# Two-block transformer on one core: seven quarter products in the down-projections of the convolutional feed-forward layers, and a new division of the weights' low parts

### What does this kernel compute?

```python
def sq_relu_mlp(h, w1, w2):
    a = jax.nn.relu(h @ w1)
    return (a * a) @ w2
...
D_FF_2 = 2816
...
def conv_ffn(h, w_up, conv_w, conv_b, w_down):
    seq = h.shape[1]
    u = h @ w_up
    up = jnp.pad(u, ((0, 0), (CONV_W - 1, 0), (0, 0)))
    u = sum(up[:, j:j + seq] * conv_w[j] for j in range(CONV_W)) + conv_b
    a, b = u[..., :D_FF_2], u[..., D_FF_2:]
    return (jax.nn.silu(a) * b) @ w_down
```

### Which lines change?

The first two blocks (8 chunks each) of both convolutional layers become SevenStages; the last block (6 chunks) stays. The products' sums are kept by token in acc; in the first of the two layers TensorE transposes them into the banks ahead of the last block's down-units, in the second VectorE adds the last block's output to them. The code that all SevenStages share moves from Mlp to a base class, Sevens. In all ten SevenStages VectorE now makes both halves of the low parts of the products with an even number (0, 2, 4, 6: those with summed weights) and GpSimd both halves of the others (1, 3, 5). In the convolutional layers ScalarE makes the high part of product 2's weights ahead of the last sums of rows. The loops over the blocks are written out, and a load of tables (ret_tables) moves to the last block of the first convolutional layer. In the diff PAIR_HIGH and PAIR_LOW are the orders in which the rows' parts are made in the convolutional layers.

```diff
+        def seven_stage(ups, down, t):
+
+            def quarter(k, n):
+
+                return down[:, t * DC + k * KS:t * DC + (k + 1) * KS, n * T:(n + 1) * T]
+            quarters = [Slab(KS, units, lambda i, n=n: [(0, T, quarter(1, n))], across=True) for n, units in ((0, 14), (1, 0))]
+            stages.append(SevenStage(stages[-1], ups + quarters, sum(st.SEVEN for st in stages), t, quarter))
...
-            up = kpn(f_w_up_2[l])
-
-            def blocks(n, first, size):
...
-            full = FF2C // DC
-            return [(blocks(full, 0, DC), 0, DC), (blocks(1, full * DC, FF2C - full * DC), full * DC, FF2C - full * DC)]
+            up, down = kpn(f_w_up_2[l]), kpn(f_w_down_2[l])
+            first = FULL * DC
+            size = FF2C - first
...
+            sevens = [seven_stage(pairs(t * DC, DC), down, t) for t in range(FULL)]
...
-        def w_low_at(st, p):
-            return w_low, SevenStage.PRODUCTS * st.number + p + 1
+        def w_low_at(st, p, h):
+            if p % 2 == 0:
+                return even_low, 8 * st.number + p + h + 1
+            return odd_low, 6 * st.number + p + h
...
-        nth_high, nth_low = ({x: n for n, x in enumerate(order)} for order in (ROWS_HIGH, ROWS_LOW))
+        PAIR_HIGH = ([("a11", 0)] + [x for k in range(1, KS) for x in (("s3", k - 1), ("a11", k))] + [("s3", KS - 1), ("raw", 0)]
+                     + [x for k in range(1, KS) for x in (("s1", k - 1), ("s2", k - 1), ("s4", k - 1), ("raw", k))]
+                     + [("s1", KS - 1), ("s2", KS - 1), ("s4", KS - 1)])
+        PAIR_LOW = ([x for k in range(KS) for x in (("a11", k), ("s3", k))]
+                    + [x for k in range(KS) for x in (("raw", k), ("s1", k), ("s2", k), ("s4", k))])
...
                     for h in range(2):
-                        if h == 0:
-                            pe.wait_ge(*w_low_at(st, p))
-                        else:
-                            pe.wait_ge(lo_split, st.split(p))
...
-                                    pe.wait_ge(*self.x_low.at(self.rows_ready(p, k) if p < 2 else 6 * KS - 1, t))
+                                    pe.wait_ge(*self.x_low.at(self.rows_ready(p, k), t))
...
+            def high_weights(self, act, st, p, h):
+
+                r = st.place(p, h)
+                act.wait_ge(*seven_in(st, p, h))
+                act.wait_ge(unit_done, st.free(p, h))
+                act.copy(w_hi[r][:], seven_raw(st, p)[:, h * 2 * T:(h + 1) * 2 * T]).then_inc(w_high, 1)
+
+            def low_weights(self, dve, st, p, h):
+
+                r = st.place(p, h)
+                dve.wait_ge(*w_high_at(st, p, h))
+                dve.tensor_tensor(w_lo[r][:], seven_raw(st, p)[:, h * 2 * T:(h + 1) * 2 * T], w_hi[r][:].bitcast(F32),
+                                  ALU.subtract).then_inc(even_low, 1)
...
+            def take_products(self, dve, st, t):
...
+                        if p == 0:
+                            add(st, p, b, block_of(b, 0), first).then_inc(alpha, 1)
...
+                if self.s4_shares_bank:
+                    self.low_weights(dve, st, 2, 0)
+                    self.second_sums(dve, t, KS - 1)
+                    self.low_weights(dve, st, 2, 1)
+                    sums(st, t, 0)
+                else:
+                    self.second_sums(dve, t, KS - 1)
+                    sums(st, t, 0)
+                    for h in range(2):
+                        self.low_weights(dve, st, 2, h)
+                for p in range(1, st.PRODUCTS):
+                    sums(st, t, p)
+                    if p in (2, 4):
+                        for h in range(2):
+                            self.low_weights(dve, st, p + 2, h)
+
...
-        class Ffn:
-
+        class Ffn(Sevens):
...
             def pe(self, pe):
-                for st, first, size, split, *_ in self.parts:
-                    def block(i, start):
-                        start = start and first == 0
-                        if start:
-                            unit(pe, st, 0, DC, a_hi, a_lo, i, ready=self.pre.low.at)
-                            unit(pe, st, 1, DC, a_hi, a_lo, i)
-                            self.pre.norm.sum(pe)
-                        for j in range(2 if start else 0, 2 * size):
-                            unit(pe, st, j, DC, a_hi, a_lo, i)
-                        if self.by_token(first):
-                            self.down_by_token(pe, st, size, split)
-                            return
-                        unit_pair(pe, st, 2 * size, size, g_hi, g_lo, i, lambda c: split.low.at(c, i))
-                        for m in range(2, DC):
-                            unit(pe, st, 2 * size + m, size, g_hi, g_lo, i)
-                    turns_from(pe, st.turns, block)
+                for t, st in enumerate(self.sevens):
+                    if t == 0:
+                        unit(pe, st, 0, DC, a_hi, a_lo, ready=self.pre.low.at)
+                        unit(pe, st, 1, DC, a_hi, a_lo)
+                        self.pre.norm.sum(pe)
+                    for j in range(0 if t else 2, st.ups):
+                        unit(pe, st, j, DC, a_hi, a_lo)
+                    self.seven_pe(pe, st, t)
+                st, size = self.st, self.size
+                for j in range(2 * size):
+                    unit(pe, st, j, DC, a_hi, a_lo)
+                if self.l == 1:
+                    self.down_by_token(pe, st, size, self.split)
+                    return
+                pe.wait_ge(*taken_sums(self.sevens[-1], 7))
+                unit_pair(pe, st, 2 * size, size, g_hi, g_lo, 0, self.split.low.at,
+                          lambda u: self.turn_sums(pe, psum[st.bank(u)], u - 2 * size, BOTH))
+                for m in range(2, DC):
+                    open_unit(pe, st, 2 * size + m, 0)
+                    self.turn_sums(pe, psum[st.bank(2 * size + m)], m, BOTH)
+                    for k in range(size):
+                        unit_chunk(pe, st, 2 * size + m, k, size, g_hi, g_lo, begun=True)
 
...
+                def gate(st, taps, j, s, c):
+                    tap2, _, tap0, silu = taps
+                    u = self.u[s][j % 2]
+                    emptied(act, st, 2 * j + s)
+                    act.activation(u, self.x[s][j % 2], ACT.Identity, bias=conv_col(self.l, 3, c),
+                                   scale=conv_col(self.l, 2, c)).then_inc(tap2.sem, 1)
+                    if st.SEVEN and j >= DC - 2:
+                        self.high_weights(act, st, j - (DC - 2), s)
+                    if s == 0:
+                        act.wait_ge(*tap0.at(2 * j))
+                        act.activation(self.x[0][j % 2], u, ACT.Silu).then_inc(silu.sem, 1)
+                for t, st in enumerate(self.sevens):
+                    for j in range(DC):
+                        first = j < KS
+                        gate(st, self.taps[t], j, 0, t * DC + j)
+                        if 1 <= j <= KS:
+                            self.high_first_sum(act, t, j - 1)
+                        elif j > KS:
+                            self.high_second_sums(act, t, j - 1 - KS)
+                        gate(st, self.taps[t], j, 1, t * DC + j + FF2C)
+                        act.wait_ge(*self.whole.at(j, t))
+                        there, src = (self.LEFT, self.kept[j]) if first else (slice(0, T), self.raw_at[j % 2])
+                        act.copy(tile(g_hi, j)[:, there], src[:, there]).then_inc(self.x_high.sem, 1)
+                    self.high_weights(act, st, 2, 0)
+                    self.high_second_sums(act, t, KS - 1)
+                    self.high_weights(act, st, 2, 1)
+                    for p in range(3, st.PRODUCTS):
+                        for h in range(2):
+                            self.high_weights(act, st, p, h)
...
+                for t, st in enumerate(self.sevens):
+                    taps = self.taps[t]
+                    if t:
+                        dve.wait_ge(*taken_sums(self.sevens[t - 1], 7))
+                    for j in range(DC):
+                        if j >= KS + 2:
+                            dve.wait_ge(*self.low_at("s4", j - 2 - KS, t))
+                        project(st, j, 0)
+                        if 1 <= j <= KS:
+                            self.first_rows(dve, t, j - 1)
+                        elif j > KS:
+                            self.second_rows(dve, t, j - 1 - KS)
+                        if j == DC - 1:
+                            self.low_weights(dve, st, 0, 1)
+                        mix(st, taps, j, 0, t * DC + j)
+                        project(st, j, 1)
+                        if 1 <= j <= KS:
+                            self.first_sum(dve, t, j - 1)
+                        elif j > KS:
+                            self.second_sums(dve, t, j - 1 - KS)
+                        if j == DC - 2:
+                            self.low_weights(dve, st, 0, 0)
+                        mix(st, taps, j, 1, t * DC + j + FF2C)
```

(168 more changed lines are left out.)

314 lines of the change are left out of this document (131 added, 183 removed).

### Where does the old version spend its time?

One profiled execution on the slowest core, in us unless ns is written; L12 is line 12 of the kernel. 1 busy time (PEld: TensorE's weight loads), 2 busy tenths in 40 slices (PEclk: granted clock), 3 DMA queues, 4 the chain that ended last, 5 costly groups with the idle time before them and its releaser, 6 DMA issues.

```text
span 2542.3 us, 34091 instructions
## 1 busy us (share of the span) xinstructions
PE 2498.5 (98%) x12467; PEld 2035.8 (80%) x12467; DVE 1283.9 (51%) x2205; ACT 795.7 (31%) x1405; POOL 1654.4 (65%) x2010
## 2 busy tenths in 40 slices
PE   8999999999999999999989999999999999999999
PEld 6778788887787878888667888888888887888887
DVE  7444765427676567533785443435343343643432
ACT  3443432215545434322554311113112013311111
POOL 5355677866664766686652777777665755877774
PEclk9999999999999999999999999999999999999999
DMA  5122655532221366452320333232322321433231
GB/s 145 42 79 83 133 136 147 133 100 79 71 76 56 100 133 151 131 133 76 99 68 19 98 100 100 86 109 88 100 69 80 99 67 66 117 100 100 88 110 67
DMA packets 281537, 243.50 MB, mean 96 GB/s; under 512 B 14292, under 2 KB 247741, under 8 KB 281277
## 3 DMA queue, kind: packets, MB, share of 16 engines
q1 hardware_dynamic: 267692, 216.11, 27.8%
q0 software_dynamic: 13056, 25.17, 5.9%
q10 hardware_dynamic: 656, 0.43, 0.1%
HBM read 239.59 MB, written 2.10 MB: 95 GB/s over the span
## 4 chain that ended last, share of the span: by engine, by line
PE 75%; DVE 13%; POOL 4%; issue 3%; ACT 2%; DMA 1%; DVEq 1%; ACTq 0%; POOLq 0%
PE proj L753 20%; PE proj L755 20%; PE proj L754 20%; POOL w_lo L1919 2%; PE proj L2997 1%; PE proj L2996 1%; PE proj L2995 1%; DVE s_lo L1429 1%; DVE top L2511 1%; DVEq L2514 1%; DVE aux L638 1%; DMA F<-in_mlp_w 1%; PE aux L3009 1%; PE proj L1159 1%; DVE acc L2449 1%
## 5 line engine op out<-in xcount | busy, mean ns | idle before, releaser
L753 PE MATMUL proj<-a_hi,w_hi 128*128 128x512 f32 x1864 | 740.5, 397 | 1.4 <-POOL w_lo L1990 1.4
L755 PE MATMUL proj<-a_hi,w_lo 128*128 128x512 f32 x1864 | 726.7, 390 | 0.0
L754 PE MATMUL proj<-a_lo,w_hi 128*128 128x512 f32 x1864 | 726.5, 390 | 0.0
L1967 POOL TENSOR_TENSOR pool_carrier<-small 128x1 f32<-128x1 f32 x393 | 92.8, 236 | 664.7 <-PE proj L755 548.4
L1990 POOL TENSOR_TENSOR w_lo<-raw,w_hi 128x512 fp32r<-128x512 f32 (+2 forms) x393 | 518.2, 1319 | 5.3
L1989 POOL TENSOR_TENSOR w_lo<-raw,w_hi 128x512 fp32r<-128x512 f32 x330 | 430.3, 1304 | 27.6
L753 PEld LDWEIGHTS proj<-a_hi,w_hi 128*128 128x128 f32 x1864 | 350.7, 188 | 84.4 <-issue 9.1
L754 PEld LDWEIGHTS proj<-a_lo,w_hi 128*128 128x128 f32 x1864 | 350.9, 188 | 73.8 <-issue 2.9
L755 PEld LDWEIGHTS proj<-a_hi,w_lo 128*128 128x128 f32 x1864 | 350.5, 188 | 74.1
L753 PE MATMUL proj<-g_hi,w_hi 128*128 128x512 f32 x720 | 283.5, 394 | 3.2 <-DVE g_lo L740 3.0
L755 PE MATMUL proj<-g_hi,w_lo 128*128 128x512 f32 x720 | 280.5, 390 | 0.0
(11 more groups left out here) (430 smaller groups left out, 3817.4 us busy)
## 6 DMA issues: line engine op xcount, KB each, us to landing
raw<-in_mlp_w SPq DMA_DIRECT2D x52, 1024.0 KB, 5.4
raw<-in_f_w_up SPq DMA_DIRECT2D x88, 512.0 KB, 4.8
raw<-in_b_w_in SPq DMA_DIRECT2D x24, 1024.0 KB, 5.2
F<-in_mlp_w POOLq DMA_DIRECT2D x36, 512.0 KB, 5.7
raw<-in_f_w_down SPq DMA_DIRECT2D x18, 1024.0 KB, 5.1
raw<-in_hgrn_w_in SPq DMA_DIRECT2D x32, 512.0 KB, 4.8
raw<-in_b_w_out SPq DMA_DIRECT2D x8, 1024.0 KB, 5.1
F<-in_mlp_w SPq DMA_DIRECT2D x6, 1024.0 KB, 7.8
```

Source lines behind the costliest of these rows:

```text
L753: pe.matmul(psum[r][:], w_hi[r][:, w], xh, start=k == 0 and not begun, stop=False, skip_group_check=begun)
L754: pe.matmul(psum[r][:], w_hi[r][:, w], xl, start=False, stop=False, skip_group_check=begun)
L755: last = pe.matmul(psum[r][:], w_lo[r][:, w], xh, start=False, stop=k == kc - 1, skip_group_check=begun)
L1967: pool.tensor_tensor(pool_carrier[:], zero, zero, ALU.add)
```

### How long did it take before?

| | |
|---|---|
| median of 3 runs | 2541.37 us (2540.39 to 2541.87) |
| the profiled execution | 2544.12 us, span 2542.3 us |
| granted TensorE clock | 0.997 |
| TensorE matmul busy | 2498.5 us, 98% |
| GpSimd busy | 1654.4 us, 65% |
| VectorE busy | 1283.9 us, 51% |
| ScalarE busy | 795.7 us, 31% |
| mean DMA rate | 96 GB/s |

### What did the forecast say?

TensorE was taken to bound the convolutional layers. Products removed (-21.8 us), transposes (+5.1) and new waits (+6) summed to -10.7 us, giving 2530.7 us, range 2521 to 2541 us.

### Did it help?

The edit saved 1.0% of the run time.

| | before | after |
|---|---|---|
| median | 2541.16 us (4 runs, 2540.39 to 2541.87) | 2513.97 us (4 runs, 2513.20 to 2517.06) |
| ratio | | 0.9895, 95% interval 0.9878 to 0.9912 |
| profiled execution, its span | 2544.12 us, 2542.3 us | 2514.43 us, 2512.6 us |

The kernel became 27.2 us faster.

The account below looks back on a forecast made before the run.

Parts of the forecast that it names:

- Products removed, 21.8 us: Convolutional layers: four blocks each lose one of eight products of 24 matmuls, 5.44 us each, taking 21.8 us off the path.
- Transposes, 5.1 us: First convolutional layer: gains 32 transposes of 128x128, costing 5.1 us, as 64 of the kind took 10.2 us.
- New waits, 6 us: Four new stages: products 2 and 3 late now and then, 1.5 us a stage, 6 us in all.
- VectorE kept up, as was said: New stages: VectorE, with added low rows, sums and low parts in each chunk's 10.9 us, just keeps up.
- The new division of low parts in the six old stages I take as even.: Six old stages: dividing low parts anew between VectorE and GpSimd changes nothing, counted as 0 us.
- What product 3 was to lose: Six old stages: product 3 loses on GpSimd what product 2 gains, so the division comes out even.
- The size of the waits: Six existing stages: they waited 4.2 us in all, the basis for 1.5 us in each new stage.
- The strongest way to a slower kernel: New stages: VectorE falls behind in the last chunks, GpSimd's DMA issues wait, 8 us stall each, 2556.7 us; slower: chance 0.10.

### Why was the prediction wrong?

The changed kernel is 27.2 us faster, where 10.7 were predicted. Most of it is two gains: 96 matmuls gone less 32 transposes (18.0 us), and the new division of low parts in the six old stages (10.4 us); new waits take back 2.4. The main cause of what the prediction missed: in the six old stages GpSimd, while it made the second half of the low part of product 0's weights, held up one operation of VectorE with both inputs in SBUF for 3.4 to 3.6 us per stage. VectorE then came late to product 2's low part, and GpSimd, which waits for VectorE there, later still with the second half, for which TensorE waited in every stage. The change has VectorE make that half. With the new division alone the old kernel went from 2540.95 to 2530.54 us, and with only product 0's second half moved to VectorE to 2530.10 us (2534.33 with only product 2's second half moved, where the hold-up stays but GpSimd's 3.0 us behind it are gone); the prediction had 0 for the division.

- **Products removed, 21.8 us.** Right. A matmul costs 0.227 us in the stream and 96 are gone. In the traces the two convolutional layers are 15.4 us shorter (726.6 and 711.2 us); with the 3.8 of transposes and the 2.4 of new waits inside them that makes 21.6. With the old division of low parts put back in all ten stages the changed kernel took 2523.30 us, still 17.7 less than before.
- **Transposes, 5.1 us.** Too much by 1.3: the 32 took 3.8 us. The last block's eight down-units took 32.6 us before (starts 1740.77 to 1773.41) and 36.4 after (1717.31 to 1753.75). The busy time of a group holds the fill of its last instruction, which overlaps the next matmul; distances of starts do not. TensorE after, at the first of the eight units:

```profile
1717.31 0.60 PE L1324 MATMUL proj<-ident,acc 128*128 128x128 f32 x4
1717.66 0.48 PE L756 MATMUL proj<-g_hi,w_hi 128*128 128x512 f32 x1
```

- **New waits, 6 us.** Too much: the four new stages took 152.0 us where four free of waits take 149.6, so 2.4. All of it is lost ahead of the second half of product 3, whose low part GpSimd makes (0.2 us in three stages, 1.2 in one, and 0.1 behind each). VectorE kept up, as was said. Most of its operations in these stages have an input in PSUM: the 128x256 subtractions for the rows' low parts took 0.43 us at most with one, and up to 1.05 with both inputs in SBUF. With product 2's weights behind the last sums again the kernel took 2518.29 us, so making them first is worth 4.3 us. The new division is even in these layers: with the old one the same four stages took 149.9 us, 2.1 less, but the units behind them came later, and the two layers as a whole took 711.6 us against 711.2.
- **"The new division of low parts in the six old stages I take as even."** This is the step that failed, by 10.4 us. It weighed only who does how much: GpSimd gains a half in one product and loses it in another. What product 3 was to lose did not come either: under the new division all six old stages take 37.4 us, as long as one in which nothing waits. The trace before had the cost in plain sight, as one 3.98 us operation among others of 0.42 us of the same shape. The group's row gives a mean, 24 operations of which six are long, and doesn't show it; minimum, median and maximum (411/415/3978 ns) do.
- **The size of the waits.** The 4.2 us of the waits were taken for all that the old stages lose. Their lengths say 7.4, and another 2.9 lay at the first units of the stages behind, where GpSimd came late with the next weights.
- **The strongest way to a slower kernel**, 8 us of stall in each new stage, did not come: the worst new stage lost 1.3 us.

With 10.4 us for the division, 2.4 for the new waits and 3.8 for the transposes the sum is -21.8 + 3.8 + 2.4 - 10.4 = -26.0 us, near the 27.2 measured. The rest, 1.2 us, is within the spread of single runs (2513.20 to 2517.06 us), and no run was made for it.

### What carries over to other kernels?

- When work moves between VectorE and GpSimd, don't only balance amounts: look at what else VectorE does in that stretch. List the durations of each VectorE operation as minimum and maximum; one that is several times its minimum while GpSimd computes may be a hold-up, and moving the GpSimd operation beside it can be enough: here one half in seven brought 10.8 us, the whole division 10.4.
- Measure what a stage loses by the distance between starts of matmuls against the undisturbed distance, not by the sum of waits: short waits are partly hidden under the record of the matmul before, and lateness is passed on to the next stage.
- Don't stop the measurement at the stage's last product: in the four new stages the new division is 2.1 us longer inside and 2.5 shorter behind, and only the length of the whole layer (711.2 against 711.6 us) says that it is even there.

### What did the runs show of the hardware?

- A VectorE operation with both inputs in SBUF is held not for one GpSimd operation but for both of a pair that follow each other at once: 3.98 us against 0.42, ending 0.3 us behind the second. It had begun 0.7 us ahead of the first one's recorded start, and alone would have been over by then, so the two recorded starts don't tell which engine came first. In the kernel with only product 2's half moved the two starts, 268.14 and 268.84 us, show the same.
- Issuing an accumulating DMA from GpSimd (1.2 to 1.4 us) did not hold VectorE: its operation with two SBUF inputs took 0.42 us in the middle of one (268.85 us, after).
- TensorE's clock fell to half for a stretch here in some profiled executions and not in others. The same place of the program before and after, where a thin stretch of matmuls has just ended (us, busy time and count of each engine, PEclk, DMA share, GB/s):

```profile
639.00:643.00 4.00, 4.00 (x16) 3.31 (x15) 0.24 (x1) 1.86 (x5) 1.94 (x2) 0.65 0.00 0
```

```profile
633.27:637.27 4.00, 4.00 (x21) 3.31 (x20) 0.79 (x2) 2.09 (x6) 1.77 (x2) 1.00 0.00 0
```

A granted clock of 0.65 over 4 us before is part of the time at 1.2 in place of 2.4 GHz. Just ahead TensorE had been busy for 2.28 of 4.4 us (634.0 to 638.4); after, it had been busy for 2.35 of 4.0 (630.0 to 634.0), and the clock stayed at 1.00. The fall accounts for 1.7 us of the 29.7 between the spans: from the third old stage to the fourth there are 419.6 us before and 417.9 after. Four of the six experiments' profiles have this stretch too, and those of the new division alone and of product 2's half alone don't, so it is not the change's doing.
